# Three products of upper and lower parts for latent attention's output projection, with the gated heads' outputs written over their values

## The chip, the cores and the metric

The kernel runs on one core of a Trainium2 chip. The metric is the device time of one execution in microseconds (us). The core's engines work from separate instruction queues: PE (TensorE) multiplies, DVE (VectorE), ACT (ScalarE) and POOL (GpSimd) work on elements, SP (SyncE) issues the DMAs. They wait for each other by semaphores.

## The reference, cut to what matters

A first block (differential attention beside a gated convolution) is followed by a second block. In the second block latent attention (8 heads) and gated linear attention (4 heads) run on the same normed input, each result is projected, gated and added:

```python
y_a = mla_branch(...)                     # 512(+16) tokens x (8 heads x 128)
y_b = gla_branch(...)                     # 512(+16) tokens x (4 heads x 256)
mix = sigmoid(gate_a) * (y_a @ w_o_mla) + sigmoid(gate_b) * (y_b @ w_o_gla)
h = h + mix @ w_out
h = h + peer_ffn(rmsnorm(h, norm_ffn), ...)
```

The change concerns `y_a @ w_o_mla` (1024 by 1024) and the place where `y_b` is kept. The expert layer `peer_ffn`, computed densely over all 16384 experts, takes more than half of the time and is not touched.

## The kernel before, in words

The program is written out by hand, engine by engine. Features lie on the 128 partitions, tokens along the free dimension, so a projection of 1024 features on 512 tokens is a chain of 8 matmuls of 128x128 weights with 128x512 data for each 128 output features.

Two ways to multiply are used. An *exact product of parts* (helper `three`, L749 to L751) takes weights and data as an upper part, rounded to the short format fp32r, and a lower part, the rest, and adds upper x upper, upper x lower and lower x upper: three matmuls in fp32r. A plain fp32 matmul takes the unsplit numbers; it shows as two records. Before the change nearly all projections use parts; that of latent attention ("oa0" to "oa3", `output_quarter`, L1181) uses plain fp32.

Weights come through a ring of four slots, loaded by SP in the order of the table `WEIGHTS`; a slot is loaded again when the last product of its old weights is done. A flag in that table says whether a group is split. POOL splits the flagged groups in the same order (`split_group`): four casts into one of two upper slots (L2471), then four subtractions that write the lower part over the weights (L2475). As there are two upper slots, the split of a group begins when the last product of the flagged group two places before it is done.

PSUM is used as four pairs of banks, given in turn to a list of jobs (`psum_jobs`). Before PE writes job n it waits until job n-4 has been emptied (`claim`, semaphores `emptied0` to `emptied3`); `filled0` to `filled3` say that a job is written.

Latent attention goes over 32 units (8 heads x 4 blocks of 128 queries). At the start of a head's first unit PE computes the output of the head before (job MO, L1117 and L1119), then transposes the unit's probabilities (MT, L1130, L1132) and computes the scores two units ahead (MS, L1096, L1097); in the other three units it also does a part of a later projection (L749 to L751). DVE does each unit's maxima (`stats_m`, L2125 to L2127) and scales probabilities (`probs_m`, L2136, L2137). ACT copies MO out of PSUM (`copy_m`, a copy at L1403) and so empties it. The jobs around a head's boundary are MO, MT, MS, MT, MS: the second MS takes MO's pair of banks.

Gated linear attention follows, head by head (4 heads). A head has eight levels of a decay product (L1157). DVE makes the scaled queries and keys of a level (L2198, L2199) from exponents that ACT makes (L1683, L1684) of differences that DVE makes (L2151); two levels can be ahead. PE fills its time between the levels with quarters of two projections: a gate "ta" (`gate_quarter`, 12 matmuls of parts) between levels 0 and 3, and "oa" (`output_quarter`, 4 fp32 matmuls) after level 5, after level 6, after level 7 and after the transposed decayed keys (L1198). ACT takes the gate out of PSUM when "ta" is done (L1698). Then follow the products inside the chunks (L1208), the states (L1216, L1218, added up by DVE at L2227 and L2229) and, in the next head, the products from the states (L1229). The heads' outputs are copied by ACT into a buffer of their own, `oT`; they are normed, gated, split and projected ("ob") later.

Of the kernel before, what the change touches and what calls it, by code (L numbers as in the profile page):

```python
# [25 lines left out]
ALU = mybir.AluOpType  # L26
# [74 lines left out]
for _name, _n in (("pre", 8), ("mix", 8), ("subln", 1), ("conv", 12), ("post", 8), ("ple", 8), ("qnorm", 3),  # L101
# [16 lines left out]
           + [(f"gk{h}", 8, 128, True) for h in range(HG)]  # L118
           + [(f"gv{g}", 8, 256, True) for g in range(4)]
           + [(f"{g}{m}", 8, 256, g == "ta") for m in range(4) for g in ("ta", "oa")]  # L120
           + [(f"gg{m}", 8, 256, True) for m in range(4)]
           + [(f"{g}{m}", 8, 256, True) for m in range(4) for g in ("tb", "ob")]
           + [(f"w2{m}", 8, 256, True) for m in range(4)] + [(f"pq{m}", 8, 256, True) for m in range(HP)])
# [149 lines left out]
def build(nc, A):  # L273
    ctx = ExitStack()
    with ctx:
# [3 lines left out]
        def sem(name):  # L279
            return ctx.enter_context(nc.semaphore(name))  # L280
# [29 lines left out]
        def view(start, *dims):  # L310
            n = int(np.prod(dims))
            assert start + n <= AREA, (start, dims)
            flat = area[:, start:start + n]
            if len(dims) == 1:
                return flat
            if len(dims) == 2:
                return flat.rearrange("p (a b) -> p a b", a=dims[0])
            return flat.rearrange("p (a b c) -> p a b c", a=dims[0], b=dims[1])

        def blocks(start, width=T):  # L320

            return area_parts[:, start:start + KD * width].rearrange("p (k t) -> p k t", k=KD)
# [16 lines left out]
        MIXIN_PARTS = (blocks(8192), blocks(12296))  # L339
        X1_PARTS = (h_lower[:, :, 0:T], blocks(12296))  # L340
        X2_PARTS = (blocks(20488), blocks(0))
        X3_PARTS = (blocks(0), blocks(9280))
        O_PARTS = (blocks(16384), blocks(9280))
        MIX_PARTS = (blocks(20480), blocks(4160))
# [8 lines left out]
        x3_gained = view(9280, KD, T)  # L353
# [8 lines left out]
        ya = qn  # L362
# [10 lines left out]
        gk = view(21376, HG, TM)  # L373
        gv = view(15488, TT, 1024)
        gvm = view(20352, 1024)
        oT = view(9280, KD, T)
        la = view(13376, TM)
        bc = [view(13904, TM), view(25040, TM)]
        dec = view(14432, 8)
        gaT = view(23488, TM)  # L380
        wl = [view(24528, T), sqbuf[:, 2112:2112 + T]]
        ql = [view(14448, T), sqbuf[:, 2640:2640 + T]]
        kl = [sqbuf[:, 3152:3152 + TM], view(24016, T)]
        attT = sqbuf[:, 3680:3680 + T]
        state = view(8256, TT, HV)
        kdt = view(19584, TT + 1, P)
        qb = view(14976, T)
        mixT = view(4160, KD, T)
        mix_tmp = view(24576, 2, T)
        gate_a = rt[:, :, 0:1024].rearrange("p s (a b) -> p s a b", a=2)  # L390
        gate_s = sq_hi[:, 0:2048].rearrange("p (s a b) -> p s a b", s=2, a=2)

# [92 lines left out]
        probs_ready = sem("probs_ready")  # L485
        x2_ready = sem("x2_ready")
        roped = sem("roped")
        kp_doubled = sem("kp_doubled")
        neg_max = sem("neg_max")
        mprobs = sem("mprobs")  # L490
# [222 lines left out]
        def _(pe):  # L713
# [459 lines left out]
            def output_quarter(h, q):  # L1173

                key = ("oa", h)
                m = q // 2
                if q == 0:
                    claim(key)
                    arrived(f"oa{h}")
                for k in range(4 * (q % 2), 4 * (q % 2) + 4):  # L1180
                    mm = pe.matmul(pair(key)[:, m, :], W(f"oa{h}")[:, k, m * P:(m + 1) * P], ya[:, k, :],  # L1181
                                   start=(k == 0), stop=(k == KD - 1))
                if q == 3:
                    fills(mm, key)

# [74 lines left out]
                sums(f"g{h}", ones, [[0, T]])  # L1260
            for h in range(1, HG):
                project_h(("gg", h))
            for m in range(4):
                project_h(("tb", m))
                project_parts(("ob", m), O_PARTS, 2)
            for m in range(4):
                project_parts(("w2", m), MIX_PARTS, 3)

# [123 lines left out]
        def _(act):  # L1392
# [225 lines left out]

            def copy_m(h):

                copy_out(("MO", h), ya[:, h, :], flat(("MO", h))[:, 0:T])

            def copy_gv(g, t):
                key = ("gv", g, t)
# [48 lines left out]
            for t in range(1, TT + 1):  # L1673
                copy_gv(3, t)
            def copy_go(h):
                copy_out(("go", h), oT[:, 2 * h:2 * h + 2, :], pair(("go", h)))

            for h in range(HG):
                b = bc[h % 2]
# [29 lines left out]
            copy_go(HG - 1)  # L1709
            when_emptied(act, ("go", HG - 1))  # L1710
            def square_head(h):
                square(f"g{h}", norm_sq(f"g{h}")[:, 0:1024].rearrange("p (a b) -> p a b", a=2),
                       oT[:, 2 * h:2 * h + 2, :])

            square_head(0)
            square_head(1)
# [18 lines left out]
            for h in range(HG):  # L1735
                if h + 1 < HG:
                    silu(h + 1)
                round_pair(8 + h, O_PARTS, 2 * h, oT)
            sigmoid(0)
            for m in range(4):  # L1740
                if m + 1 < 4:
# [116 lines left out]
        def _(dve):  # L1858
# [273 lines left out]
            def probs_m(u):  # L2132
# [3 lines left out]
                link(dve.reciprocal(st[:, 3:4], st[:, 2:3]))  # L2136
                dve.tensor_scalar(mp[:, u % 3, 0:n], mp[:, u % 3, 0:n], st[:, 3:4], None, ALU.mult).then_inc(mprobs, 1)  # L2137

            probs_m(0)
            for u in range(len(UNITS_M)):  # L2140
                if u + 1 < len(UNITS_M):
                    probs_m(u + 1)
                if u + 2 < len(UNITS_M):
                    stats_m(u + 2)


            def level_difference(h, n):
# [42 lines left out]
            for h in range(HG):  # L2190
                for n in range(1, 8):
                    dve.wait_ge(level_exp, 7 * h + n)

                    if n > 2:
                        when_filled(dve, ("lev", h, n - 2))
                    elif h:
                        when_filled(dve, ("kd", h - 1))
                    dve.tensor_tensor(ql[n % 2], gq[:, h, :], wl[n % 2], ALU.mult)  # L2198
                    dve.tensor_tensor(kl[n % 2][:, 0:T], gk[:, h, 0:T], wl[n % 2], ALU.mult).then_inc(level_qk, 1)  # L2199
                    dve.wait_ge(level_qk, 7 * h + n)  # L2200
                    if n < 6:
# [31 lines left out]
                empties(ins, key)  # L2233
            for h in range(HG):
                r = inverse(f"g{h}", T)
                for e in range(2):
                    scale_by(oT[:, 2 * h + e, :], oT[:, 2 * h + e, :], V("gnorm", e), r, e == 1)
            dve.wait_ge(normed, NORM[f"g{HG - 1}"] + 1)
            for h in range(HG):
                when_emptied(dve, ("gg", h))  # L2240
                o = oT[:, 2 * h:2 * h + 2, :]
                dve.tensor_tensor(o, o, gate_s[:, h % 2, :, :], ALU.mult).then_inc(pair_made, 1)
                if h:
                    split_pair(7 + h, O_PARTS, 2 * h - 2, oT)
            split_pair(11, O_PARTS, 6, oT)
# [427 lines left out]
```

## Time and profile before

| | |
|---|---|
| median of 3 runs | 2572.47 us (2569.82 to 2572.77) |
| the profiled execution | 2570.56 us, its span 2568.8 us |
| PE busy | 2495.6 us, 97% of the span |
| DVE / ACT / POOL busy | 56% / 39% / 26% of the span |
| mean granted clock of TensorE | 0.995 |
| latent attention, about | 510 to 683 us from the span's start |
| gated linear attention, about | 696 to 869 us |
| PE busy on plain fp32 matmuls with 128x512 data, the costliest lines | "oa" L1181 57.6 us, L738 46.1, L845 40.1, L831 26.9 |

The page's first part gives the busy time of each engine. Its fourth part follows the chain of work back from the last instruction and says which engine held it. Within a stretch, the timeline gives each instruction with its start, its duration and, in brackets, the idle time ahead of it and what ended it. The ends of matmuls are modelled, so two of them that follow each other overlap in the timeline; the chain of waits gives the time from one start to the next.

### The profile page before, as it was taken

To read this page: it belongs to the slowest core of one execution; us is meant where nothing else is said; L and a number is where in the kernel's file an instruction comes from. 1 tells how busy PE (TensorE), PEld (TensorE's weight loads), DVE (VectorE), ACT (ScalarE), POOL (GpSimd) and SP (SyncE) were. 2 spreads that over 40 slices of the span, in tenths; PEclk is the share of its full clock that TensorE was granted. 3 is DMA by queue.
4 is the path that set the end of the run, shared out by engine and by line. 5 is a ranking of instruction groups with operands and counts; after the bars stand their busy time and mean duration, and the time that the engine had idled before them with its cause. 6 is when DMAs were issued, how large, how long until landed. Compare 5 with 4: busy or idle time off the path is not lost.

```text
span 2568.8 us, 29988 instructions
## 1 busy us (share of the span) xinstructions
PE 2495.6 (97%) x11731; PEld 1496.6 (58%) x11864; DVE 1451.3 (56%) x2475; ACT 1014.3 (39%) x1738; POOL 659.6 (26%) x588
## 2 busy tenths in 40 slices
PE   8999999899999899999999999999999999999999
PEld 6776675488767587785444445454544444444444
DVE  6454263423376322599949889888844444444443
ACT  4134336823332420323237667676632222222221
POOL 5564372123321277776650000000000000000000
PEclk9999999999999999999999999999999999999999
DMA  5222122111111123224333555455495555555550
GB/s 179 93 82 101 65 91 79 31 52 50 50 50 49 50 87 126 84 81 164 148 148 116 196 213 201 176 213 205 177 361 207 197 199 205 211 208 208 210 201 33
DMA packets 71804, 359.47 MB, mean 140 GB/s; under 512 B 5536, under 2 KB 38560, under 8 KB 45808
## 3 DMA queue, kind: packets, MB, share of 16 engines
q1 hardware_dynamic: 71664, 357.55, 38.2%
q8 instruction: 94, 1.54, 0.3%
q14 instruction: 46, 0.38, 0.0%
HBM read 286.09 MB, written 71.30 MB: 139 GB/s over the span
## 4 chain that ended last, share of the span: by engine, by line
PE 91%; DVE 5%; ACT 2%; issue 1%; POOL 1%; DMA 0%; SPq 0%; DVEq 0%; ACTq 0%; POOLq 0%
PE ps L1369 9%; PE ps L1367 9%; PE ps L1368 9%; PE ps L749 8%; PE ps L1317 8%; PE ps L1318 8%; PE ps L1316 8%; PE ps L750 8%; PE ps L751 8%; PE ps L1341 2%; PE ps L1181 2%; PE ps L738 2%; PE ps L845 2%; PE ps L831 1%; PE ps L1157 1%
## 5 line engine op out<-in xcount | busy, mean ns | idle before, releaser
L1316 PE MATMUL ps<-sqbuf,wring 128*128 128x512 bf16 x996 | 378.1, 380 | 7.4 <-DVE wring L2398 6.2
L1317 PE MATMUL ps<-sqbuf,wring 128*128 128x512 bf16 x1004 | 380.9, 379 | 2.9 <-ACT area L1403 1.5
L1318 PE MATMUL ps<-sqbuf,wring 128*128 128x512 bf16 x1000 | 379.8, 380 | 1.2 <-issue 0.2
L2475 POOL TENSOR_TENSOR wring_parts<-wring,wring_parts 128x512 fp32r<-128x512 f32 x244 | 345.0, 1444 | 6.6 <-ACT wring_parts L1764 1.5
L2405 DVE TENSOR_TENSOR area<-area 128x4096 bf16<-128x4096 f32 x32 | 141.6, 4425 | 354.2 <-ACT area L1807 354.2
L2471 POOL CAST wring_parts<-wring 128x512 fp32r<-128x512 f32 x236 | 167.7, 752 | 591.9 <-PE ps L751 466.6
L1807 ACT ACTIVATE area<-area 128x4096 bf16<-128x4096 f32 x32 | 115.7, 3617 | 454.8 <-PE ps L1369 453.8
L749 PE MATMUL ps<-resid_parts,wring_parts 128*128 128x512 f32 (+1 forms) x528 | 201.5, 382 | 6.2 <-DVE normed_x_parts L1918 3.3
L1798 ACT ACTIVATE normed_x<-normed_x,rt 128x128 bf16<-128x128 bf16 x512 | 186.4, 389 | 40.6 <-DVE normed_x L2374 40.6
L750 PE MATMUL ps<-normed_x_parts,wring_parts 128*128 128x512 f32 (+1 forms) x528 | 197.3, 374 | 0.0
L751 PE MATMUL ps<-resid_parts,wring_parts 128*128 128x512 f32 (+1 forms) x528 | 196.4, 372 | 0.0
L2389 DVE TENSOR_REDUCE area<-ps 128x512 f32<-128x1024 f32 x128 | 156.4, 1223 | 66.9 <-PE ps L1341 66.9
L1367 PE MATMUL ps<-area 128*128 128x512 bf16 x503 | 190.6, 379 | 0.5
L1368 PE MATMUL ps<-cst,area 128*128 128x512 bf16 x502 | 190.3, 379 | 0.6
L1369 PE MATMUL ps<-area 128*128 128x512 bf16 x502 | 190.3, 379 | 0.6
L1369 PE MATMUL ps<-cst,area 128*128 128x512 bf16 x502 | 190.3, 379 | 0.5
L1367 PE MATMUL ps<-cst,area 128*128 128x512 bf16 x501 | 189.9, 379 | 0.5
L1368 PE MATMUL ps<-area 128*128 128x512 bf16 x501 | 189.9, 379 | 0.5
L1403 ACT ACTIVATE area<-ps 128x1024 f32<-128x1024 f32 (+6 forms) x94 | 66.8, 714 | 288.0 <-PE ps L751 179.5
L1788 ACT ACTIVATE area<-ps 128x512 f32<-128x512 f32 x128 | 75.6, 593 | 251.8 <-PE ps L1318 251.8
L750 PE MATMUL ps<-area_parts,wring_parts 128*128 128x512 f32 x440 | 173.3, 394 | 0.0
L1318 PEld LDWEIGHTS ps<-sqbuf,wring 128*128 128x128 bf16 x1024 | 100.3, 98 | 121.2 <-issue 0.8
(256 smaller groups left out, 4565.9 us busy)
## 6 DMA issues: line engine op xcount, KB each, us to landing
wring<-in_weights_dram SPq DMA_DIRECT2D x65, 1024.0 KB, 4.8
area<-in_vT_dram SPq DMA_DIRECT2D x32, 2048.0 KB, 8.0
wring<-in_uT_dram SPq DMA_DIRECT2D x16, 2048.0 KB, 9.5
area<-in_uT_dram SPq DMA_DIRECT2D x16, 2048.0 KB, 9.2
hidden_table<-area SPq DMA_DIRECT2D x32, 1024.0 KB, 10.2
gate_table<-area SPq DMA_DIRECT2D x8, 4096.0 KB, 18.9
normed_x<-gate_table SPq DMA_DIRECT2D x32, 1024.0 KB, 10.6
rt<-hidden_table SPq DMA_DIRECT2D x16, 1024.0 KB, 11.6
```

The source lines that it names most:

```text
L749: pe.matmul(out, a_up, b_up, start=first, stop=False)
L750: pe.matmul(out, a_up, b_low, start=False, stop=False)
L751: return pe.matmul(out, a_low, b_up, start=False, stop=last)
L1316: pe.matmul(out, u_hi[:, k, n], h_hi[:, k, :], start=(k == 0), stop=False)
L1317: pe.matmul(out, u_hi[:, k, n], h_lo[:, k, :], start=False, stop=False)
L1318: mm = pe.matmul(out, u_lo[:, k, n], h_hi[:, k, :], start=False, stop=(k == KD - 1))
L1367: pe.matmul(out, v_hi[:, j, d], c_hi[:, j, :], start=(g == 0 and j == 0), stop=False)
L1368: pe.matmul(out, v_hi[:, j, d], c_lo[:, j, :], start=False, stop=False)
L1369: mm = pe.matmul(out, v_lo[:, j, d], c_hi[:, j, :], start=False, stop=ends)
L1798: ins = act.activation(gateB[:, q, i, 0, :], oneB[:, q, i, :], ACT.Copy, scale=entT[:, 2, t:t + 1])
L2471: ins = nc.gpsimd.tensor_copy(up[:, d, :], W(name)[:, d, :])
L2475: ins = nc.gpsimd.tensor_tensor(low[:, d, :], W(name)[:, d, :], up[:, d, :], ALU.subtract)
```

## The change

The groups "oa0" to "oa3" are flagged, so POOL splits them too. `output_quarter` does three matmuls of parts for each plain one. For this the outputs of latent attention are kept in two parts (`Y_PARTS`): ACT's copy out of PSUM rounds to the upper part, and a new DVE instruction (`lower_latent`, L2173 of the new program) subtracts it from the PSUM job, writes the lower part and empties the job, which ACT did before. The outputs of the gated heads are no longer kept in `oT`: a head's output replaces its values `gv` (`head_out`), by chunks of 128 tokens with a step of 1024, and its lower part later replaces it there (`split_head`); the projection "ob" reads it so (`project_heads`). Small buffers move in the area, which adds no instruction.

```diff
-           + [(f"{g}{m}", 8, 256, g == "ta") for m in range(4) for g in ("ta", "oa")]
+           + [(f"{g}{m}", 8, 256, True) for m in range(4) for g in ("ta", "oa")]
...
+        Y_PARTS = (blocks(0), blocks(6144))
+        O_UP = blocks(0)
...
-                    arrived(f"oa{h}")
+                up, low = split_arrived(f"oa{h}") if q == 0 else W_parts(f"oa{h}")
+                d = slice(m * P, (m + 1) * P)
                 for k in range(4 * (q % 2), 4 * (q % 2) + 4):
-                    mm = pe.matmul(pair(key)[:, m, :], W(f"oa{h}")[:, k, m * P:(m + 1) * P], ya[:, k, :],
-                                   start=(k == 0), stop=(k == KD - 1))
+                    mm = three(pair(key)[:, m, :], (up[:, k, d], low[:, k, d]),
+                               (Y_PARTS[0][:, k, :], Y_PARTS[1][:, k, :]), k == 0, k == KD - 1)
...
+                        mm = three(out, (up[:, k, d], low[:, k, d]),
+                                   (O_UP[:, k, :].rearrange("p (c t) -> p c t", c=TT),
+                                    head_out(area_parts, k // 2)[:, k % 2, :, :]), k == 0, k == KD - 1)
...
-                project_parts(("ob", m), O_PARTS, 2)
+                project_heads(m)
...
-                copy_out(("MO", h), ya[:, h, :], flat(("MO", h))[:, 0:T])
+                when_filled(act, ("MO", h))
+                act.activation(Y_PARTS[0][:, h, :], flat(("MO", h))[:, 0:T], ACT.Copy).then_inc(latent_up, 1)
...
-                copy_out(("go", h), oT[:, 2 * h:2 * h + 2, :], pair(("go", h)))
+                copy_out(("go", h), head_out(area, h), by_chunk(pair(("go", h))))
...
+            def lower_latent(h):
+
+                key = ("MO", h)
+                dve.wait_ge(latent_up, h + 1)
+                empties(dve.tensor_tensor(Y_PARTS[1][:, h, :], flat(key)[:, 0:T], Y_PARTS[0][:, h, :], ALU.subtract), key)
+
             probs_m(0)
             for u in range(len(UNITS_M)):
                 if u + 1 < len(UNITS_M):
                     probs_m(u + 1)
                 if u + 2 < len(UNITS_M):
                     stats_m(u + 2)
+                if u and UNITS_M[u][1] == 0:
+                    lower_latent(UNITS_M[u][0] - 1)
+            lower_latent(HM - 1)
```

DVE at the first boundary between two heads of latent attention, before: the maxima of the scores two units ahead (`ps` is the PSUM job MS), then the scaling of the next probabilities.

```order
L2125 MEMSET ps 64x64 [waits filled3]
L2126 TENSOR_REDUCE small<-ps 128x1 [waits dve_step]
L2127 TENSOR_SCALAR small<-small 128x1 [waits dve_step]
L2136 RECIPROCAL small<-small 128x1 [waits emptied3]
L2137 TENSOR_SCALAR sqbuf<-sqbuf,small 128x400 [waits dve_step]
```

The same place after the change; `area_parts` holds the two parts of the latent outputs.

```order
L2155 MEMSET ps 64x64 [waits filled3]
L2156 TENSOR_REDUCE small<-ps 128x1 [waits dve_step]
L2157 TENSOR_SCALAR small<-small 128x1 [waits dve_step]
L2173 TENSOR_TENSOR area_parts<-ps,area_parts 128x512 [waits latent_up]
L2166 RECIPROCAL small<-small 128x1 [waits emptied3]
L2167 TENSOR_SCALAR sqbuf<-sqbuf,small 128x400 [waits dve_step]
```

The new subtraction, which empties MO, stands behind the maxima of the scores two units ahead.

POOL in the head stage, before: the split of "ta1" and the start of that of "ta2" (`filled0` is here the last product of "gv3", `filled2` that of "ta0").

```order
L2471 CAST wring_parts<-wring 128x512 [waits filled0,w_in3]
L2471 CAST wring_parts<-wring 128x512 x3
L2475 TENSOR_TENSOR wring_parts<-wring,wring_parts 128x512 [waits part_rounded]
L2475 TENSOR_TENSOR wring_parts<-wring,wring_parts 128x512 x3
L2471 CAST wring_parts<-wring 128x512 [waits filled2,w_in1]
```

The same place after the change: the split of "ta1", now behind that of "oa0" and waiting for the last product of "ta0" (`filled2`), and the start of that of "oa1", which waits for that of "oa0" (`filled1`).

```order
L2517 CAST wring_parts<-wring 128x512 [waits filled2,w_in3]
L2517 CAST wring_parts<-wring 128x512 x3
L2521 TENSOR_TENSOR wring_parts<-wring,wring_parts 128x512 [waits part_rounded]
L2521 TENSOR_TENSOR wring_parts<-wring,wring_parts 128x512 x3
L2517 CAST wring_parts<-wring 128x512 [waits filled1,w_in0]
```

Each head has two splits in place of one; the split of the next "ta" begins when the head's own "ta" is done, that of the next "oa" when the head's own "oa" is done.

## Rows read from the trace of the kernel before

**Rows 1.** The page, parts 1 and 4: busy time by engine; the chain that ended last.

```profile
PE 2495.6 (97%) x11731; PEld 1496.6 (58%) x11864; DVE 1451.3 (56%) x2475; ACT 1014.3 (39%) x1738; POOL 659.6 (26%) x588
...
PE 91%; DVE 5%; ACT 2%; issue 1%; POOL 1%; DMA 0%; SPq 0%; DVEq 0%; ACTq 0%; POOLq 0%
```

**Rows 2.** Chain of waits, second gated head: start us, us to the next piece, what.

```profile
738.66 0.14 issue
...
740.82 0.23 PE ps L749
...
743.60 0.89 PE ps L1157 x8
...
758.08 3.44 PE ps L1181 x8
761.51 0.89 PE ps L1157 x8
```

**Rows 3.** Chain of waits, second MS behind a boundary of latent heads: first, fifth, seventh.

```profile
543.14 0.45 PE ps L1096 x2
...
631.97 0.45 PE ps L1096 x2
...
668.66 0.45 PE ps L1096 x2
```

**Rows 4.** Timeline, DVE and ACT at these boundaries: start, duration, instruction, [idle before it].

```profile
543.65 0.15 DVE L2127 TENSOR_SCALAR small<-small 128x1 f32<-128x1 f32 x1
...
629.97 0.60 ACT L1403 ACTIVATE area<-ps 128x512 f32<-128x512 f32 x1 [2.35 <-PE ps L1119]
...
632.48 0.15 DVE L2127 TENSOR_SCALAR small<-small 128x1 f32<-128x1 f32 x1
...
669.17 0.15 DVE L2127 TENSOR_SCALAR small<-small 128x1 f32<-128x1 f32 x1
```

**Rows 5.** Timeline, DVE beside a split of POOL, start of the first gated head.

```profile
698.05 6.90 POOL L2475 TENSOR_TENSOR wring_parts<-wring,wring_parts 128x512 fp32r<-128x512 f32 x4
...
702.02 0.68 DVE L2166 TENSOR_TENSOR sqbuf<-ps,cst 128x512 f32<-128x512 f32 x1
...
703.73 1.76 DVE L2199 TENSOR_TENSOR sqbuf<-area 128x512 f32<-128x512 f32 x1
```

**Rows 6.** Timeline, second gated head: "ta" done, POOL's split, keys of level 6.

```profile
753.77 1.02 ACT L1698 ACTIVATE rt<-ps 128x1024 f32<-128x1024 f32 x1 [8.47 <-PE ps L751]
...
758.51 3.23 POOL L2471 CAST wring_parts<-wring 128x512 fp32r<-128x512 f32 x4 [31.93 <-DMA wring<-in_weights_dram]
...
759.62 1.09 DVE L2199 TENSOR_TENSOR sqbuf<-area 128x512 f32<-128x512 f32 x1
```

**Rows 7.** Timeline, fourth gated head: the same, and level 6 on PE.

```profile
836.77 1.03 ACT L1698 ACTIVATE rt<-ps 128x1024 f32<-128x1024 f32 x1 [8.49 <-PE ps L751]
...
836.87 2.74 POOL L2471 CAST wring_parts<-wring 128x512 fp32r<-128x512 f32 x4 [27.22 <-PE ps L751]
...
839.69 6.62 POOL L2475 TENSOR_TENSOR wring_parts<-wring,wring_parts 128x512 fp32r<-128x512 f32 x4
...
845.11 1.75 DVE L2199 TENSOR_TENSOR sqbuf<-area 128x512 f32<-128x512 f32 x1
...
847.00 1.13 PE L1157 MATMUL ps<-area,sqbuf 128*128 128x128 f32 x8 [2.14 <-DVE sqbuf L2199]
```

**Rows 8.** Timeline, PE from the states' products into the next quarter: third and last head.

```profile
780.27 2.02 PE L1229 MATMUL ps<-area 128*128 128x128 f32 x16 [1.33 <-DVE area L2229]
...
782.83 0.40 PE L749 MATMUL ps<-resid_parts,wring_parts 128*128 128x512 f32 x1
...
866.00 3.17 PE L1229 MATMUL ps<-area 128*128 128x128 f32 x16 [2.23 <-DVE area L2229]
...
870.16 0.39 PE L749 MATMUL ps<-resid_parts,wring_parts 128*128 128x512 f32 x1
```

**Rows 9.** Busy time by stretch: PE, PEld, DVE, ACT, POOL, granted clock, DMA share, GB/s.

```profile
844.00:848.00 4.00, 1.86 (x12) 1.06 (x11) 3.97 (x4) 0.00 (x0) 2.31 (x2) 1.00 0.00 0
866.00:870.00 4.00, 4.00 (x19) 3.81 (x20) 0.00 (x0) 0.79 (x1) 0.00 (x0) 0.58 0.00 0
```

More of the change, by code:

```diff
@@ L341, in build @@
         X2_PARTS = (blocks(20488), blocks(0))
-        X3_PARTS = (blocks(0), blocks(9280))
-        O_PARTS = (blocks(16384), blocks(9280))
-        MIX_PARTS = (blocks(20480), blocks(4160))
+        X3_PARTS = (blocks(0), blocks(4160))
+        Y_PARTS = (blocks(0), blocks(6144))
+        O_UP = blocks(0)
+        MIX_PARTS = (blocks(20480), blocks(10368))
         Q_PARTS = (blocks(16384), blocks(20480))
@@ L352, in build @@
         x2_gained = view(0, KD, T)
-        x3_gained = view(9280, KD, T)
+        x3_gained = view(4160, KD, T)
         eT = view(4096, KD, T)
@@ L375, in build, with head_out, by_chunk @@
         gvm = view(20352, 1024)
[L376 to L379, printed above, removed]
+        la = view(24016, TM)
+        bc = [view(24544, TM), view(25072, TM)]
+        dec = view(10240, 8)
         gaT = view(23488, TM)
-        wl = [view(24528, T), sqbuf[:, 2112:2112 + T]]
-        ql = [view(14448, T), sqbuf[:, 2640:2640 + T]]
-        kl = [sqbuf[:, 3152:3152 + TM], view(24016, T)]
+        wl = [view(5632, T), sqbuf[:, 2112:2112 + T]]
+        ql = [view(4096, T), sqbuf[:, 2640:2640 + T]]
+        kl = [sqbuf[:, 3152:3152 + TM], view(5120, T)]
         attT = sqbuf[:, 3680:3680 + T]
-        state = view(8256, TT, HV)
+        state = view(14464, TT, HV)
         kdt = view(19584, TT + 1, P)
-        qb = view(14976, T)
-        mixT = view(4160, KD, T)
+        qb = view(4608, T)
+        mixT = view(10368, KD, T)
         mix_tmp = view(24576, 2, T)
+        def head_out(ring, h):
+            return (ring[:, 15488:15488 + TT * 1024].rearrange("p (c n) -> p c n", c=TT)[:, :, HV * h:HV * (h + 1)]
+                    .rearrange("p c (e t) -> p e c t", e=2))
+        def by_chunk(ap):
+            return ap.rearrange("p e (c t) -> p e c t", c=TT)
         gate_a = rt[:, :, 0:1024].rearrange("p s (a b) -> p s a b", a=2)
@@ L487, in build @@
         roped = sem("roped")
+        latent_up = sem("latent_up")
         kp_doubled = sem("kp_doubled")
@@ L1262, in _, with project_heads @@
                 project_h(("gg", h))
+            def project_heads(m):
+                key = ("ob", m)
+                claim(key)
+                up, low = split_arrived(f"ob{m}")
+                for a in range(2):
+                    d = slice(a * P, (a + 1) * P)
+                    out = pair(key)[:, a, :].rearrange("p (c t) -> p c t", c=TT)
+                    for k in range(KD):
+                        if m == 0 and a == 0 and k % 2 == 0:
+                            pe.wait_ge(pair_split, 8 + k // 2 + 1)
+                        mm = three(out, (up[:, k, d], low[:, k, d]),
+                                   (O_UP[:, k, :].rearrange("p (c t) -> p c t", c=TT),
+                                    head_out(area_parts, k // 2)[:, k % 2, :, :]), k == 0, k == KD - 1)
+                fills(mm, key)
             for m in range(4):
                 project_h(("tb", m))
-                project_parts(("ob", m), O_PARTS, 2)
+                project_heads(m)
             for m in range(4):
@@ L1711, in square_head @@
             def square_head(h):
-                square(f"g{h}", norm_sq(f"g{h}")[:, 0:1024].rearrange("p (a b) -> p a b", a=2),
-                       oT[:, 2 * h:2 * h + 2, :])
+                square(f"g{h}", norm_sq(f"g{h}")[:, 0:1024].rearrange("p (e c t) -> p e c t", e=2, c=TT),
+                       head_out(area, h))
             square_head(0)
@@ L1737, in _ @@
                     silu(h + 1)
-                round_pair(8 + h, O_PARTS, 2 * h, oT)
+                act.wait_ge(pair_made, 8 + h + 1)
+                act.activation(by_chunk(O_UP[:, 2 * h:2 * h + 2, :]), head_out(area, h), ACT.Copy).then_inc(pair_rounded, 1)
             sigmoid(0)
@@ L2233, in _, with split_head @@
                 empties(ins, key)
+            def split_head(h):
+                dve.wait_ge(pair_rounded, 8 + h + 1)
+                dve.tensor_tensor(head_out(area_parts, h), head_out(area, h), by_chunk(O_UP[:, 2 * h:2 * h + 2, :]),
+                                  ALU.subtract).then_inc(pair_split, 1)
             for h in range(HG):
@@ L2236, in _ @@
                 for e in range(2):
-                    scale_by(oT[:, 2 * h + e, :], oT[:, 2 * h + e, :], V("gnorm", e), r, e == 1)
+                    o = head_out(area, h)[:, e, :, :]
+                    scale_by(o, o, V("gnorm", e), r.rearrange("p (c t) -> p c t", c=TT), e == 1)
             dve.wait_ge(normed, NORM[f"g{HG - 1}"] + 1)
@@ L2240, in _ @@
                 when_emptied(dve, ("gg", h))
-                o = oT[:, 2 * h:2 * h + 2, :]
-                dve.tensor_tensor(o, o, gate_s[:, h % 2, :, :], ALU.mult).then_inc(pair_made, 1)
+                o = head_out(area, h)
+                dve.tensor_tensor(o, o, by_chunk(gate_s[:, h % 2, :, :]), ALU.mult).then_inc(pair_made, 1)
                 if h:
-                    split_pair(7 + h, O_PARTS, 2 * h - 2, oT)
-            split_pair(11, O_PARTS, 6, oT)
+                    split_head(h - 1)
+            split_head(HG - 1)
             for m in range(4):
```

1 line of the change is left out of this document (removed).

## The prediction

> **What bounds the kernel now.** I read the page's first and fourth part first: PE is busy for 97% of the span, and 91% of the chain that ended last is PE [rows 1]. So each matmul that goes is worth its own time, unless PE then waits for another engine at that place, and each wait that is put in front of PE costs its whole length. Then I read the two stages that the change touches, by the chain of waits, which gives true distances from start to start, and by the timeline of PE, DVE, ACT and POOL. In latent attention PE runs almost without a gap, also over the boundaries between heads, where the second scores job starts at 631.97 [rows 3]. In the gated heads PE, DVE and POOL are close to each other: in the second head level 6 follows the quarter of "oa" with no gap [rows 2], while in the fourth PE sits idle for 2.14 us ahead of the same level and waits for DVE [rows 7]. The only difference there is when POOL splits weights. This last comparison decides the forecast.
>
> **The matmuls of "oa": less work on PE.** A quarter of plain fp32 takes from 758.08 to 761.51, 3.44 us for 4 matmuls. A quarter of "ta", which has the form that "oa" gets, takes from 740.82 to 743.60, 2.78 us for its 12 matmuls of parts [rows 2]. So a quarter gets 0.66 us shorter, and 4 heads x 4 quarters give 10.6 us, if nothing takes their place.
>
> **The new wait at the boundaries of latent heads: +12.0 us.** Before, ACT emptied job MO; its copy starts at 629.97 and takes 0.60, long before PE wants the banks again at 631.97 [rows 3, 4]. Now DVE empties it, and on DVE the subtraction stands behind the maxima of the scores two units ahead, whose last step runs from 632.48 to 632.63 [rows 4]. The nearest row for the subtraction, which has one input in PSUM and one in SBUF and 512 elements, takes 0.68 [rows 5]: it ends at 633.31. From DVE's end to PE's start there are 0.14 [rows 2]: 633.45, which is 1.48 after 631.97. A job that starts after a wait also takes longer: level 6 takes 1.13 after one [rows 7], 0.89 without [rows 2], so 0.24 more. That is 1.72 for a boundary. There are seven (first, fifth and seventh stand in the rows), and at each the last step of the maxima starts 0.51 behind the scores job [rows 3, 4]. All that PE has queued behind that job (the quarter of a side projection, the next transposes) slides with it, since PE had no gap to give. DVE's next instruction waits for ACT anyway. 7 x 1.72 = 12.0. From below: without the restart and with 0.1 of overlap on DVE 1.4 each, 9.7. From above: the subtraction takes 1.76, as one with two SBUF inputs does beside POOL [rows 5], 2.8 each, 19.6. I take 12.0, from the row of the same shape. The eighth, after the last head, has four jobs to hide behind and costs nothing.
>
> By the Trainium skill, "SBUF — State Buffer", section "Who interferes with whom", a DVE instruction with two SBUF inputs shares a read port with GpSimd instructions that read SBUF and one of the two waits for the other, while one with at most one SBUF input doesn't; the rows agree (0.68 with PSUM as one input and 1.76 with two SBUF inputs, both beside POOL's subtractions), and by it the sum keeps 12.0, without it 19.6. The same rule speaks against the change in the next stage, where POOL gets four more groups to split.
>
> **The gated heads: POOL's splits move onto DVE's chain, and take the saving back.** Before, the splits that fall into the first three heads wait for their weights to arrive: in the second head "ta" is done at 753.77, POOL starts at 758.51, and the keys of level 6 are ready at 760.71, in time for PE at 761.51 [rows 2, 6]. In the fourth head the weights are there already, and POOL starts as soon as "ta" is done, at 836.87 behind 836.77. DVE's products from SBUF then take 1.75 each, the keys of level 6 are ready only at 846.86, and level 6 starts at 847.00, 10.23 after the end of "ta", against 7.74 in the second head [rows 2, 6, 7]. By the new order POOL splits the next "ta" at that moment in every head, since its weights were loaded a head before. So in heads one to three level 6 starts 2.49 later plus 0.24 of restart, and the three quarters behind it save 3 x 0.66 = 1.98: +0.75 a head, +2.25 for three. The first quarter's saving is lost, since level 6 waits for DVE and not for PE. Head four has that pattern already: it loses its first quarter's saving too and keeps 1.98. Together +0.3 in place of -10.6. The other four splits start when "oa" is done, beside the states, which read PSUM, and beside the first keys of the next head, which have a whole "ta" quarter (2.78) to spare: nothing. If that cover fails, one subtraction's wait, 1.1 (1.76 less 0.68), on three heads, 3.3.
>
> **TensorE's clock: +6.4 us.** The wait ahead of level 6 grows by the shorter quarter, from 2.14 to 2.8 us. After 2.14 us the granted clock stayed at 1.00, the 2.4 GHz level; after a wait of 2.23, behind the last head, it was 0.58 over the next 4 us, so mostly at the 1.2 GHz level [rows 7 to 9]. From the states' products to the second triple of the next quarter it took 4.16 there (866.00 to 870.16) and 2.56 after a wait of 1.33 (780.27 to 782.83): 1.60 more [rows 8]. Four heads, 6.4. From below zero (none falls), from above 2 us each, a little over the row, 8. I take 6.4, as the nearest row behind a longer wait fell.
>
> **Edits that I cost at nothing.** The gated heads' outputs get the same number of ACT and DVE instructions of the same size, with runs of 128 elements. "ob" gets the same matmuls, with one of three reading such runs. The new POOL work itself (4 x about 9.4 us, by 2.74 and 6.62 [rows 7]) lies beside PE; the split of "oa" for the first head takes the place of that of "ta1". Buffers in new places cost nothing.
>
> **The sum.** 12.0 + 0.3 + 6.4 = 18.7 on the profiled execution's 2570.56: 2589.3. That execution is 1.9 below the median of the runs, 2572.47, which gives 2591.2. I forecast 2590.
>
> **The rivals.**
> - *The clock holds in the heads*: 12.3 on the same base, 2583 to 2585. For it: behind 2.14 us of waiting the clock stayed [rows 7, 9]. Against it: behind 2.23 us it fell [rows 8, 9].
> - *POOL's splits don't hit DVE's chain* (it has slack, or POOL starts later): the boundaries' 12.0 less 10.6, 2572 to 2574, no change. For it: the second head as it was. Against it: the fourth head.
> - *The new wait isn't last at the boundaries* (DVE reaches the subtraction earlier): 0.3 + 6.4, 2577 to 2579. The order of DVE's instructions speaks against it.
> - *Faster: PE's work decides.* PE is the engine that bounds, its 10.6 go in full, the waits at the boundaries are covered by other gaps of PE and the splits run beside: 2560 to 2562. This decides if PE's gaps at both places stay below 0.2 us. The rows of the fourth head and the position of the subtraction speak against it. The Trainium skill, "Perfetto Trace Analysis", section "Identifying the Most-Contended Engine", says to improve the engine with the highest occupancy first, which is PE here; taken alone it gives this result, and no row of a gap supports it.
> - *More is lost*: products on steps of 128, or the upper ends above (19.6, 3.3, 8), 2598 and over.
>
> **How the numbers follow.** The forecast (both stages, clock falling, 2586 to 2595) 46%; the clock holds 19%; the splits miss DVE 10%; the wait isn't last 8%; faster 7%; more is lost 10%. A measurement of this kernel can tell about 0.2%, 5 us, from no change. Slower by over that is the first two, most of the last, and half of the fourth: 0.78. Within it are the third and the other half: 0.15. Faster: 0.07. The range from 2575 to 2598 leaves out the faster case, most of the third and the last; the likeliest case's own range is 2586 to 2595.
>
> **What would show it.** In the profile after: seven gaps of PE of about 1.5 us ahead of the second scores job behind a boundary, ended by the new DVE subtraction, whose duration is near 0.68; quarters of "oa" of 2.78; in each of the four heads a gap of about 2.8 ahead of level 6, ended by DVE's keys (L2199 before), with POOL's casts starting 0.1 after the end of "ta"; a granted clock clearly under 1 behind it; no gap at the second and third quarter. If PE passes the boundaries without a gap, or level 6 starts less than 8 us after the end of "ta" in heads one to three, the prediction is wrong in that step. If the clock stays at 1.00 there, it is 6 us too high.

## The result, and the profile after

The changed kernel takes 2587.57 us (median of 4 runs, 2584.97 to 2588.05) against 2571.14 for the kernel before beside it: 1.0062 of it, with a 95% interval of 1.0044 to 1.0079. It is slower by 16.4 us, where the sum expected 18.7 and the forecast was 2590. The profiled execution took 2587.1 us, its span 2585.0, against 2570.56 and 2568.8.

The page after, parts 1 and 4 (busy time by engine; the chain that ended last), to be read beside [rows 1]:

```profile
PE 2501.0 (97%) x11928; PEld 1511.0 (58%) x11928; DVE 1461.1 (57%) x2483; ACT 1014.6 (39%) x1738; POOL 689.5 (27%) x620
...
PE 89%; DVE 6%; ACT 2%; issue 2%; POOL 1%; DMA 0%; SPq 0%; DVEq 0%; ACTq 0%; POOLq 0%
```

PE is still busy for 97%, so this line says nothing of what happened. The chain does: PE lost 2 points of a 2585 us span to DVE and to issue. To find where, I cut the span at four instructions that both kernels have. Timeline of the kernel before: the first transpose of latent attention, the first level of the gated heads with its wait; then the group of the experts' reductions, with the start of the first and the last.

```profile
514.22 0.30 PE L1130 MATMUL ps<-cst,sqbuf 128*128 128x128 f32 x1 [1.41 <-DVE sqbuf L2137]
696.01 1.16 PE L1157 MATMUL ps<-sqbuf,area 128*128 128x128 f32 x8 [0.46 <-ACT area L1403]
L2389 DVE TENSOR_REDUCE area<-ps x128: 1212/1225/1229, 1355.9 to 1861.9; 128x512 f32<-128x1024 f32 x128
```

The same three of the kernel after:

```profile
512.57 0.30 PE L1141 MATMUL ps<-cst,sqbuf 128*128 128x128 f32 x1 [1.41 <-DVE sqbuf L2167]
705.29 1.16 PE L1168 MATMUL ps<-sqbuf,area 128*128 128x128 f32 x8 [0.46 <-ACT area L1431]
L2435 DVE TENSOR_REDUCE area<-ps x128: 1215/1225/1229, 1370.5 to 1878.2; 128x512 f32<-128x1024 f32 x128
```

| stage | before | after | difference |
|---|---|---|---|
| up to latent attention | 514.22 | 512.57 | -1.65 |
| latent attention | 181.79 | 192.72 | +10.93 |
| gated heads to the experts | 659.9 | 665.2 | +5.3 |
| from there to the end of the span | 1212.9 | 1214.5 | +1.6 |

The first and the last stage hold nothing of the change and cancel. The two in the middle are the prediction's two.

*Latent attention.* Waits of PE in 500 to 690 us (who waited for whom: total, times, longest), and the timeline around the fifth boundary (start, duration, instruction, [idle before it and what ended it]), PE and DVE:

```profile
PE ps L1107 <- DVE area_parts L2173: 9.2, 7, 1.3
```

```profile
636.34 0.27 PE L1143 MATMUL ps<-cst,sqbuf 128*16 128x128 f32 x1
637.93 0.71 PE L1107 MATMUL ps<-area 128*128 128x264 f32 x2 [1.32 <-DVE area_parts L2173]
...
637.12 0.15 DVE L2157 TENSOR_SCALAR small<-small 128x1 f32<-128x1 f32 x1
637.20 0.68 DVE L2173 TENSOR_TENSOR area_parts<-ps,area_parts 128x512 fp32r<-128x512 f32 x1
```

There are seven gaps, each ended by the new subtraction, which takes 0.68 and stands behind the last step of the maxima. The scores job starts 1.59 after the transpose ahead of it; in the first experiment below it is 0.11 (632.44 to 632.55). So from start to start the wait is 1.48. The bracket says 1.32, as it counts from the modelled end of the matmul before.

*Gated heads.* Timeline of the second head after (ACT takes "ta", POOL's split, the keys of level 6, level 6, the first row of the states), then the end of "ta" and the states of the fourth:

```profile
765.31 1.03 ACT L1727 ACTIVATE rt<-ps 128x1024 f32<-128x1024 f32 x1 [8.48 <-PE ps L762]
765.41 2.74 POOL L2517 CAST wring_parts<-wring 128x512 fp32r<-128x512 f32 x4 [13.27 <-PE ps L762]
...
773.69 1.75 DVE L2238 TENSOR_TENSOR sqbuf<-area 128x512 f32<-128x512 f32 x1
...
775.58 1.62 PE L1168 MATMUL ps<-area,sqbuf 128*128 128x128 f32 x8 [2.88 <-DVE sqbuf L2238]
...
792.03 0.42 DVE L2266 COPY area<-ps 128x256 f32<-128x256 f32 x1 [2.75 <-PE ps L1230]
...
852.95 1.03 ACT L1727 ACTIVATE rt<-ps 128x1024 f32<-128x1024 f32 x1 [8.46 <-PE ps L762]
...
878.04 0.42 DVE L2266 COPY area<-ps 128x256 f32<-128x256 f32 x1 [2.75 <-PE ps L1230]
```

The picture of the old fourth head [rows 7] now stands in every head: POOL begins 0.1 behind "ta", DVE's keys take 1.75, and PE waits 2.88 ahead of level 6. From "ta" to the states it took 26.55, 26.72, 26.72 and 25.09 us in heads one to four, against 24.32, 24.39, 24.39 and 27.11 before.

Why the fourth is 1.6 shorter than the second and third is seen in the clock. Busy time by stretch, the 4 us from the start of level 6 in heads one to four (PE, PEld, DVE, ACT, POOL, granted clock, DMA share, GB/s):

```profile
731.92:735.92 4.00, 4.00 (x15) 3.57 (x16) 3.18 (x6) 1.23 (x2) 0.00 (x0) 0.60 0.00 0
775.58:779.58 4.00, 4.00 (x15) 3.45 (x16) 3.19 (x6) 1.44 (x2) 0.00 (x0) 0.57 0.01 4
819.42:823.42 4.00, 4.00 (x16) 3.33 (x17) 3.18 (x6) 1.42 (x2) 0.00 (x0) 0.63 0.00 0
863.21:867.21 4.00, 4.00 (x23) 3.50 (x24) 3.18 (x6) 0.64 (x1) 0.00 (x0) 1.00 0.02 6
```

After the same wait the clock fell to mostly 1.2 GHz in three heads and stayed at 2.4 GHz in the fourth. It then also stayed up behind the last head, where it had fallen before [rows 8, 9], but it was low through the second sums of the heads' norms. Timeline of PE there, the second sums and the second triple of matmuls behind them before, then the states' products with the second triple behind them, and the second sums with theirs, after:

```profile
892.44 1.96 PE L831 MATMUL ps<-sqbuf,cst 128*128 128x512 f32 x4 [1.46 <-ACT sqbuf L1411]
...
894.93 0.40 PE L749 MATMUL ps<-resid_parts,wring_parts 128*128 128x512 f32 x1
```

```profile
880.16 2.02 PE L1241 MATMUL ps<-area 128*128 128x128 f32 x16 [2.23 <-DVE area L2268]
...
882.72 0.39 PE L760 MATMUL ps<-resid_parts,wring_parts 128*128 128x512 f32 x1
...
905.00 3.75 PE L842 MATMUL ps<-sqbuf,cst 128*128 128x512 f32 x4 [1.14 <-ACT sqbuf L1439]
...
909.54 0.40 PE L760 MATMUL ps<-resid_parts,wring_parts 128*128 128x512 f32 x1
```

The second sums took 3.75 in place of 1.96 (1.8 more), and to the second triple behind them it is 4.54 in place of 2.49 (2.05 more). The granted clock in the 4 us from their start was 0.50, against 1.00 before; in the 4 us from the start of the first sums, just ahead, it was low in both kernels (0.63 before, 0.50 after), so the low stretch lasted longer here. From the states' products to the second triple of the next quarter it is 2.56 (880.16 to 882.72), against 4.16 in [rows 8].

### The profile page after: what moved, and what is told of

It is laid out like the page before. It is cut to its first block, busy times and chain, and to the rows that moved or that the text cites. A ratio compares the mean times of both kernels' runs of the same rounds, so it can differ in the third digit from the quotient of the medians.

```text
span 2585.0 us, 30293 instructions
## 1 busy us (share of the span) xinstructions
PE 2501.0 (97%) x11928; PEld 1511.0 (58%) x11928; DVE 1461.1 (57%) x2483; ACT 1014.6 (39%) x1738; POOL 689.5 (27%) x620
## 3 DMA queue, kind: packets, MB, share of 16 engines
q8 instruction: 95, 1.56, 0.2%
## 4 chain that ended last, share of the span: by engine, by line
PE 89%; DVE 6%; ACT 2%; issue 2%; POOL 1%; DMA 0%; SPq 0%; DVEq 0%; ACTq 0%; POOLq 0%
PE ps L760 9%; PE ps L761 9%; PE ps L762 9%; PE ps L1397 9%; PE ps L1396 9%; PE ps L1395 9%; PE ps L1344 8%; PE ps L1346 8%; PE ps L1345 8%; PE ps L1369 2%; PE ps L749 2%; PE ps L856 1%; PE ps L842 1%; PE ps L1107 1%; PE ps L825 1%
## 5 line engine op out<-in xcount | busy, mean ns | idle before, releaser
L1344 PE MATMUL ps<-sqbuf,wring 128*128 128x512 bf16 x1024 | 389.3, 380 | 7.5 <-DVE wring L2444 6.2
L1346 PE MATMUL ps<-sqbuf,wring 128*128 128x512 bf16 x1024 | 389.6, 380 | 0.0
L1345 PE MATMUL ps<-sqbuf,wring 128*128 128x512 bf16 x1024 | 389.5, 380 | 0.0
L2521 POOL TENSOR_TENSOR wring_parts<-wring,wring_parts 128x512 fp32r<-128x512 f32 x260 | 368.0, 1445 | 6.9 <-ACT wring_parts L1794 1.5
L2517 POOL CAST wring_parts<-wring 128x512 fp32r<-128x512 f32 x252 | 174.8, 735 | 576.0 <-PE ps L762 526.9
L761 PE MATMUL ps<-area_parts,wring_parts 128*128 128x512 f32 x504 | 199.6, 396 | 0.0
L1395 PE MATMUL ps<-cst,area 128*128 128x512 bf16 x512 | 194.0, 379 | 0.0
L1396 PE MATMUL ps<-cst,area 128*128 128x512 bf16 x512 | 194.0, 379 | 0.0
L1397 PE MATMUL ps<-cst,area 128*128 128x512 bf16 x512 | 194.0, 379 | 0.0
L1395 PE MATMUL ps<-area 128*128 128x512 bf16 x512 | 194.0, 379 | 0.0
L1396 PE MATMUL ps<-area 128*128 128x512 bf16 x512 | 194.0, 379 | 0.0
L1397 PE MATMUL ps<-area 128*128 128x512 bf16 x512 | 194.0, 379 | 0.0
L760 PE MATMUL ps<-area_parts,wring_parts 128*128 128x512 f32 x440 | 179.0, 407 | 7.8 <-POOL wring_parts L2521 5.8
L762 PE MATMUL ps<-area_parts,wring_parts 128*128 128x512 f32 x440 | 173.7, 395 | 0.0
## 6 DMA issues: line engine op xcount, KB each, us to landing
normed_x<-gate_table SPq DMA_DIRECT2D x32, 1024.0 KB, 10.6
```

What stands on the lines that cost most here:

```text
L760: pe.matmul(out, a_up, b_up, start=first, stop=False)
L761: pe.matmul(out, a_up, b_low, start=False, stop=False)
L762: return pe.matmul(out, a_low, b_up, start=False, stop=last)
L1344: pe.matmul(out, u_hi[:, k, n], h_hi[:, k, :], start=(k == 0), stop=False)
L1345: pe.matmul(out, u_hi[:, k, n], h_lo[:, k, :], start=False, stop=False)
L1346: mm = pe.matmul(out, u_lo[:, k, n], h_hi[:, k, :], start=False, stop=(k == KD - 1))
```

## The experiments

Theory: three things make the time, the subtraction's place in DVE's order, POOL's splits beside DVE's products, and the clock behind the waits. The rivals were that DVE is short of time in either place whatever the order, that the shorter quarter alone exposes DVE's chain, and that the new layout costs something. The kernel before took 2572.57 (27 runs) beside the first four experiments and 2571.51 (10 runs) beside the last four.

**Early subtraction** (e1). The subtraction goes ahead of the maxima:

```diff
-                if u + 2 < len(UNITS_M):
-                    stats_m(u + 2)
                 if u and UNITS_M[u][1] == 0:
                     lower_latent(UNITS_M[u][0] - 1)
+                if u + 2 < len(UNITS_M):
+                    stats_m(u + 2)
```

> The changed kernel with one edit: at a boundary between latent heads DVE's subtraction stands ahead of the maxima of the scores two units ahead, where DVE sat idle for 3.5 us, in place of behind them. Theory (the subtraction's place in DVE's order costs 1.48 of wait and 0.10 of restart at each of seven boundaries, 11.1 us): the seven gaps of 1.32 us ahead of the second scores job vanish, the maxima start when they did, 2587.6 - 11.1 = 2576.5 (2574 to 2579). Rival (DVE is short of time there whatever the order): the maxima come later, a gap moves to the next transposes, and the time stays at 2584 to 2588.

Measured 2574.19 (11 runs), 1.0013 of before (1.0004 to 1.0022). Timeline at the fifth boundary, PE and DVE:

```profile
632.44 0.27 PE L1143 MATMUL ps<-cst,sqbuf 128*16 128x128 f32 x1
632.55 0.61 PE L1107 MATMUL ps<-area 128*128 128x264 f32 x2
...
631.33 0.69 DVE L2173 TENSOR_TENSOR area_parts<-ps,area_parts 128x512 fp32r<-128x512 f32 x1 [2.39 <-ACT area_parts L1650]
632.47 0.11 DVE L2155 MEMSET ps<- 64x64 f32 x1 [0.44 <-PE ps L1108]
```

The subtraction fits into DVE's idle time, 0.44 is still left behind it, and the seven gaps are gone. The stage from the first transpose to the heads takes 181.84 (514.97 to 696.81), as before the change. Theory held, rival fell. The time is 2.3 under the value expected; its executions lie between 2572.22 and 2581.23, with mean clocks from 0.994 to 0.989.

**Late splits** (e2). POOL waits for the keys of level 6 ahead of the split that follows "ta":

```diff
                     when_filled(pool, last_job(SPLIT[i - NU]))
+                if SPLIT[i - NU][:2] == "ta":
+                    pool.wait_ge(level_qk, 7 * int(SPLIT[i - NU][2]) + 6)
```

> The changed kernel with one added wait on POOL: the split that began when a head's 'ta' was done now begins when DVE has made the keys of level 6 of that head. Theory (POOL's splits slow DVE's products from SBUF on the way to level 6): in all four heads the gap of 2.87 ahead of level 6 falls below 0.5, DVE's products of levels 5 and 6 take 0.7 each, each head is about 2.7 shorter, 4 x 2.7 = 10.8, and with the clock that no longer falls behind the gap (about 1.4 in three heads) up to 15: 2587.6 less 11 to 15, 2573 to 2577. Rival A (DVE's chain to level 6 is the bound by itself, now that PE's quarter is 0.66 shorter): a gap of 1.5 or more stays, 2582 to 2587. Rival B (the split only moves the conflict to level 7 and to the decayed keys): a gap of 1 to 2.5 ahead of level 7 or of the transposes of the decayed keys, 2579 to 2585.

Measured 2567.95 (11 runs), 0.9989 (0.9980 to 0.9998): 19.6 less than the changed kernel, more than the 11 to 15 expected. Timeline of the second head:

```profile
762.22 1.02 ACT L1727 ACTIVATE rt<-ps 128x1024 f32<-128x1024 f32 x1 [8.33 <-PE ps L762]
...
767.64 0.69 DVE L2238 TENSOR_TENSOR sqbuf<-area 128x512 f32<-128x512 f32 x1
...
768.49 3.24 POOL L2519 CAST wring_parts<-wring 128x512 fp32r<-128x512 f32 x4 [19.16 <-DVE sqbuf L2238]
...
769.13 1.05 PE L1168 MATMUL ps<-area,sqbuf 128*128 128x128 f32 x8
...
784.01 0.42 DVE L2266 COPY area<-ps 128x256 f32<-128x256 f32 x1 [2.35 <-PE ps L1230]
```

Level 6 has no wait, and no other takes its place: both rivals fell. From "ta" to the states it is 21.79 (762.22 to 784.01), 2.60 under the 24.39 of before, and in all four heads 21.59 to 21.81. That is 4 quarters x 0.65: the saving of PE's work, which the change had bought and lost, comes out in full. The step that I sized too small is the gap. By the bracket it was 2.88, but from "ta" to the states a head of the changed kernel at full clock took 25.09, and 21.79 is 3.30 less: the bracket leaves out the restart of level 6 (0.24 by [rows 2, 7]), and the remaining 0.18 was not traced. Four times 3.30 is 13.2. The rest is the clock: the profiled execution has neither the three falls (4.8) nor the long second sums (2.05). That part is no fixed gain, as other executions of this version are up to 5 us slower than its median.

**POOL's splits alone** (e3). "oa" is one plain product again, ACT copies the latent output as before, and only the flag of the groups stays:

```diff
-                    mm = three(pair(key)[:, m, :], (up[:, k, d], low[:, k, d]),
-                               (Y_PARTS[0][:, k, :], Y_PARTS[1][:, k, :]), k == 0, k == KD - 1)
+                    mm = pe.matmul(pair(key)[:, m, :], up[:, k, m * P:(m + 1) * P], ya[:, k, :],
+                                   start=(k == 0), stop=(k == KD - 1))
```

> One part alone: POOL also splits the groups of 'oa', but latent attention's output is left as before (ACT copies it, no subtraction on DVE) and 'oa' is one plain fp32 product with the upper part of its weights (the lower part is left out), so that PE has the work of before. Theory: a gap of about 2.1 ahead of level 6 in all four heads, as the fourth had it before, heads one to three longer by 2.5 to 2.7 each, 7.5 to 8.2, and up to 4 more where the clock falls: 2571.1 plus 7.5 to 12, 2578.5 to 2583. Rival (POOL's splits are not what delays DVE; the shorter quarters alone expose its chain): no gap in heads one to three, 2569 to 2573.

Measured 2585.56 (5 runs), 1.0047 (1.0033 to 1.0061): the splits alone, with PE's work as it was, cost 13.0; the changed kernel loses less in its heads (5.3) only because its quarters are shorter. Timeline of the second head, and the granted clock from level 6 in heads one to four:

```profile
766.12 1.75 DVE L2228 TENSOR_TENSOR sqbuf<-area 128x512 f32<-128x512 f32 x1
...
768.01 1.13 PE L1168 MATMUL ps<-area,sqbuf 128*128 128x128 f32 x8 [2.15 <-DVE sqbuf L2228]
```

```profile
722.15:726.15 4.00, 4.00 (x12) 2.17 (x13) 3.17 (x6) 1.45 (x2) 0.00 (x0) 0.65 0.00 0
768.01:772.01 4.00, 4.00 (x16) 2.33 (x17) 3.17 (x6) 1.46 (x2) 0.00 (x0) 1.00 0.00 0
812.23:816.23 4.00, 4.00 (x16) 2.33 (x17) 3.17 (x6) 1.47 (x2) 0.00 (x0) 1.00 0.00 0
856.44:860.44 4.00, 4.00 (x12) 2.76 (x13) 3.17 (x6) 0.48 (x1) 0.00 (x0) 0.57 0.00 0
```

The waits are those of the old fourth head, 2.14 to 2.16 in all four. "ta" to states is 27.12 in heads two and three (+2.73, the +2.5 plus restart of the prediction) and 28.76 and 28.78 in one and four, where the clock fell. I expected 2583 at most: 3 x 2.73 = 8.2, two falls of 1.65, and the rest again at the sums behind the heads (3.75 for the second). The rival (a shorter quarter is needed to expose DVE) fell.

**The layout alone** (e4). Latent output and "oa" as before the change, the gated heads' outputs over their values:

```diff
-                up, low = split_arrived(f"oa{h}") if q == 0 else W_parts(f"oa{h}")
+                    arrived(f"oa{h}")
...
-                act.activation(Y_PARTS[0][:, h, :], flat(("MO", h))[:, 0:T], ACT.Copy).then_inc(latent_up, 1)
+                copy_out(("MO", h), ya[:, h, :], flat(("MO", h))[:, 0:T])
```

> The other part alone: the gated heads' outputs replace their values and buffers move as in the change, but latent attention's output and 'oa' are as before (plain fp32, its groups not split). Theory: same number of instructions of the same size, nothing: 2569 to 2573, squares, normed products and subtractions of the same length. Rival (runs of 128 elements are slower for ACT, DVE or PE): the squares or 'ob' longer, 2574 to 2580.

Measured 2571.93 (11 runs), 0.9999 (0.9990 to 1.0008). The edits that were costed at nothing cost nothing.

**Both edits** (e5), **the split one level earlier** (e6), **the split behind the decayed keys** (e7). All three have the early subtraction; they differ in what POOL waits for:

```diff
+                if SPLIT[i - NU][:2] == "ta":
+                    pool.wait_ge(level_qk, 7 * int(SPLIT[i - NU][2]) + 6)   # e5; e6: + 5
+                    pool.wait_ge(kd_ready, int(SPLIT[i - NU][2]) + 1)       # e7 in its place
```

> Both edits on the changed kernel: the subtraction of the latent outputs ahead of the maxima, and POOL's split behind a head's 'ta' delayed until the keys of level 6 are made. Theory: the costs lie in two stages one behind the other and add up: the late splits ran in 2568.0, and the seven boundaries give back 10.9 to 11.1 as the early subtraction showed: 2556 to 2559, faster than the kernel before by 0.5% to 0.65%. Rival (the stages trade: the 11 us come back as another wait in the heads or as more falls of the clock): 2562 to 2568.

> As with both edits, but POOL's split begins one level earlier, when the keys of level 5 are made. Theory (POOL's subtractions, not its casts, hold DVE's products to 1.75 each; casts only to 1.1): the casts now lie beside the products of level 6, 0.4 longer each, the subtractions behind them, and the gap ahead of level 6 stays below 0.5: within 2 us of both edits. Rival (any overlap of the split with level 6 costs the whole 2.87): gaps of 1.5 to 2.9, 8 to 14 us above both edits.

> As with both edits, but POOL's split begins still later, when DVE has made the decayed keys, about 6.7 us behind the keys of level 6. Theory (only products on the way to level 6 count; from there the split has a head's rest to hide in and ends about 3 us ahead of the next head's 'ta'): within 2 us of both edits. Rival (the split ends too late): PE waits for POOL's parts at the first 'ta' quarter of the next heads, 1 to 4 us in each of three heads, 3 to 12 us above both edits.

Measured: e5 2559.60 (0.9957, 0.9944 to 0.9971), e6 2563.17 (0.9968, 0.9956 to 0.9980), e7 2556.44 (0.9946, 0.9933 to 0.9960). The two costs add up, as they lie in stages one behind the other. e5 is a little over its range: its heads take 21.59 to 21.81 as in e2, but in its profiled execution the clock was low through the second sums (3.75 for them, 1.96 in e2 and e7). The rival of e6 fell, but my own number did too (3.6 above e5, not 2). Timeline of e6, second head, POOL, DVE and PE:

```profile
755.28 3.63 POOL L2519 CAST wring_parts<-wring 128x512 fp32r<-128x512 f32 x4 [16.27 <-DVE area L2238]
...
757.34 1.09 DVE L2237 TENSOR_TENSOR area<-sqbuf,area 128x512 f32<-128x512 f32 x1
758.35 1.10 DVE L2238 TENSOR_TENSOR sqbuf<-area 128x512 f32<-128x512 f32 x1
...
759.60 1.13 PE L1168 MATMUL ps<-area,sqbuf 128*128 128x128 f32 x8 [0.38 <-DVE sqbuf L2238]
```

Beside casts a product of two SBUF inputs takes 1.1, beside subtractions 1.75, alone 0.68. Three products on the chain at +0.4 are 1.2, more than the chain had to spare, and each head is 0.8 to 1.0 longer than in e5 (22.62 from "ta" to the states in the second, against 21.81): the four together are 3.5 of the 3.6. In e7 nothing of the split lies beside the chain; it lies beside DVE's first work for the next head, and it is POOL above all that gets longer. POOL in e7, and the split of an "oa" in the changed kernel, beside which DVE has a single instruction, with one input in PSUM (L2260, 1.22):

```profile
762.95 4.48 POOL L2519 CAST wring_parts<-wring 128x512 fp32r<-128x512 f32 x4 [19.68 <-DVE sqbuf L2255]
```

```profile
788.16 2.28 POOL L2517 CAST wring_parts<-wring 128x512 fp32r<-128x512 f32 x4 [13.28 <-PE ps L762]
```

PE waits nowhere for POOL's parts, so the rival of e7 fell too. e7 is the fastest version, 29 us under the changed kernel that ran beside it (e8, below) and 15 under the one before. Its chain is PE for 91% again.

By the Trainium skill, "SBUF — State Buffer", section "Summary: rules for kernel authors", when DVE has two SBUF inputs while GpSimd reads SBUF the one that issues second blocks until the first is done, and one should schedule whichever is off the critical path. The runs agree that the two slow each other and that the place decides: the same four casts take 2.28 or 4.48, a product of the same size 0.68 or 1.75, and moving POOL alone is worth 19.6 us, 13.2 of it without the clock.

**The changed kernel again** (e8), unedited.

> The changed kernel once more, unedited, beside the same runs of the kernel before: 2584 to 2588. The clock is what is looked at: if the length of the wait decided whether the granted clock falls behind it, the same three heads would show the fall (26.6 to 26.7 from the end of 'ta' to the states, against 25.1 without). If something else in the execution decides, other heads will show it.

Measured 2585.57 (5 runs), 1.0060 (1.0046 to 1.0074). The granted clock from level 6, heads one to four:

```profile
734.04:738.04 4.00, 4.00 (x15) 3.42 (x16) 3.17 (x6) 1.44 (x2) 0.00 (x0) 0.58 0.00 0
777.78:781.78 4.00, 4.00 (x16) 3.38 (x17) 3.17 (x6) 1.43 (x2) 0.00 (x0) 0.66 0.01 4
821.55:825.55 4.00, 4.00 (x23) 3.50 (x24) 3.18 (x6) 1.44 (x2) 0.00 (x0) 1.00 0.00 0
863.76:867.76 4.00, 4.00 (x15) 3.42 (x16) 3.17 (x6) 0.64 (x1) 0.00 (x0) 0.58 0.01 2
```

The waits are the same to 0.03 us, but now the third head is spared and not the fourth. From "ta" to the states the heads take 26.65, 26.68, 25.11 and 26.73. So a fall costs 1.6, and the wait alone doesn't decide it.

## Why the prediction was right, and where it was off

**Quarters of "oa".** 2.78 predicted. In the changed kernel's chain of waits the second quarter of the second head runs from 781.98 to 784.71: 2.73.

```profile
781.98 0.23 PE ps L760
...
784.71 0.44 PE ps L1210 x4
```

**The boundaries, +12.0: the mechanism and the restart were right, the wait was put too long.** The stage grew by 10.93, 1.56 for a boundary in place of 1.72. The prediction's start of 631.97 comes from the chain, and that counts a job that follows another from the modelled end of the one before; the timeline has this job start at 631.81. So the predicted 1.48 stands against the bracket's 1.32. That it equals the measured distance from start to start, 1.48, is chance. The chain of waits of the changed kernel, fifth boundary, shows where the 0.16 went:

```profile
637.28 0.61 DVE area_parts L2173
637.89 0.04 issue
637.93 0.71 PE ps L1107 x2
```

The subtraction adds 0.61 behind the last step of the maxima, not 0.68, since the two overlap on DVE (637.20 against 637.12 + 0.15), and PE starts 0.04 behind it, not 0.14. The restart was as taken: the first two matmuls of the job take 0.71 in the chain, against 0.45 without a wait [rows 3], 0.26 more where 0.24 was predicted. 1.32 + 0.26 = 1.58, beside the 1.56 of the stage; counted from start to start, the same 1.58 splits into 1.48 and 0.10, as in the expectation of e1. e1 shows that the place in DVE's order was the whole cause.

**The heads without the clock, +0.3: right.** Level 6 starts 10.27 behind "ta" in the second head (765.31 to 775.58), predicted 10.23. Predicted +0.75 for each of heads one to three; a head at full clock takes 25.09 to 25.11 against 24.39, +0.71. Predicted -1.98 for the fourth; measured -2.02 (25.09 against 27.11). Together 3 x 0.71 - 2.02 = +0.1. That POOL's splits cause it was argued from two heads of one trace; e2 and e3 show it from both sides.

**The clock, +6.4: the price right, the count wrong.** One fall costs 1.6, as taken from [rows 8]. But it fell in three heads and not in four (4.8), the old fall behind the last head went in that execution (-1.6), which the sum had not counted, and the low clock at the sums behind the heads lasted through the second of them (+2.05 with the matmuls behind them), which it had not foreseen. Net +5.2 in this stage. That this is close to 6.4 is luck: two errors of 1.6 down and one of 2.05 up leave 1.2. That step failed as it was put: it treated the fall as a fixed result of a longer wait.

**Edits at nothing: right** (e4). 10.9 + 0.1 + 5.2 = 16.2, as in the span; 18.7 was predicted.

**The rivals.** "PE's work decides" was wrong for this change but named a gain that exists: e2 and e7 get the 10.6, at 2.6 to 2.7 a head in heads one to three. "The clock holds" would have been 2583 to 2585; the execution with three falls and one saved was 2587.1. The other two (splits that miss DVE, a wait that is not last) are what e2 and e1 made of the kernel by hand.

## What to carry to other kernels

When a change hands work to an engine with time to spare, look at the moment at which that work may begin, not at its length: here POOL was 27% busy, and starting one of its two splits in each head some 6 us later was worth 19.6 us, the clock's share included. When the last reader of a buffer moves to another engine, put the new reader where that engine is idle; the same subtraction cost 11 us behind the maxima and nothing ahead of them. A saving on the bounding engine is only real where no other engine's chain ends within the saved time.

## What the hardware showed that was not expected

The clock behind a wait is not a fixed cost. Over the ten profiles of this case, it fell behind none of the 30 waits of 1.27 to 1.34 ahead of the states' products, behind 2 of 6 waits of 2.14 to 2.16 ahead of level 6, behind 7 of 10 waits of 2.23 behind the last head, and behind 9 of 12 waits of 2.85 to 2.88. What decides in the single case stays open; no run here was made to settle it. By the Trainium skill, "TensorE: Matmul & The Clock Gate", section "Part 1: The HAM clock gate (the "warmup" mystery)", the monitor behind the clock runs freely and isn't set off by the kernel, so that one kernel shows different numbers of slow matmuls from run to run. The two profiles of the changed kernel agree, with the fourth head spared in one and the third in the other.

It also spreads the times: the eleven executions of e2 reach from 2565.14 us at a mean clock of 0.996 to 2573.26 at 0.992. A difference of 3 us, such as that between e5 and e7, can be for the most part the clock's: the second sums alone are 1.8 of it in the two profiled executions.
